# Where the low part of each weight block is subtracted: all of it on VectorE

### Which function is being tuned?

```python
def mixer_block(xn, ...):
    proj = xn @ w_in                       # 1024 x 5648
    z, xbc, dt_raw, g_b, g_c, u = jnp.split(proj, PROJ_SPLITS, axis=-1)
    xbc = jax.nn.silu(causal_depthwise_conv(xbc, ssd_conv_w) + ssd_conv_b)
    xs, bs, cs = jnp.split(xbc, ...)
    dt = jax.nn.softplus(dt_raw + dt_bias)
    y = ssd_chunked_scan(xs_h * dt_h[..., None], dt_h * a, bs, cs)   # two chunks of 128
    y = y + d_skip * xs_h
    y_ssd = gated_group_rms_norm(y, z, ssd_norm_w, N_GROUPS)
    y_sc = rms_norm(g_b * causal_depthwise_conv(g_c * u, sc_conv_w), sc_norm_w)
    return jnp.concatenate([y_ssd, y_sc], axis=-1) @ w_out           # 2048 x 1024
...
h = h + mixer_block(rms_norm(h, norm1_w), ...)
h = h + moe_block(rms_norm(h, norm2_w), ...)     # per expert: 1024 x 2048, then 1024 x 1024
return rms_norm(h, final_norm_w)
```

### What was edited?

GpSimd's `split_lo` goes, with the semaphore `lo_pool` and every wait on it. VectorE's `split_lo` waits for both high halves and subtracts all 2048 columns in one instruction, at the same places in its program. GpSimd's other work keeps its order; in its group sums a wait for its own result is added. The waits on `lo_pool` that go in the queue of loads and on TensorE stood beside waits on `lo_dve`, which stay.

```diff
@@ gpsimd
-            def split_lo(slot, ready):
-                pool.wait_ge(hi_ready, ready)
-                pool.tensor_tensor(wlo[:, slot % 2, 1024:2048], wblk[:, slot, 1024:2048],
-                                   whi[:, slot % 2, 1024:2048].bitcast(F32), ALU.subtract).then_inc(lo_pool, 1)
-            for b in range(4):
-                split_lo(b % WSLOTS, 2 * b + 2)
...
                 pool.tensor_tensor(sq_ssd[:, 4 * g, :], sq_ssd[:, 4 * g, :], sq_ssd[:, 4 * g + 1, :], ALU.add)\
                     .then_inc(g_summed, 1)
+                pool.wait_ge(g_summed, g + 1)
...
                 pool.wait_ge(bias_hi_ready, 2 * n + 2)
-                pool.wait_ge(lo_pool, LAST + 3 + n)
...
-            for n, b in enumerate(range(LAST + 2, LAST + 5)):
-                split_lo(b % WSLOTS, 2 * b + 2)
-                if n < 2:
-                    bias_lo(n)
+            for n in range(2):
+                bias_lo(n)
             pool.wait_ge(ms_ready, 2)
             pool.tensor_tensor(mix_rstd, mix_ms, power, ALU.pow).then_inc(mix_rstd_ready, 1)
             bias_lo(2)
-            for b in range(LAST + 5, BLOCKS):
-                split_lo(b % WSLOTS, 2 * b + 2)
-                bias_lo(b - LAST - 2)
+            for n in range(3, len(BIAS_PIECES)):
+                bias_lo(n)
@@ vector
             def split_lo(b):
-                dve.wait_ge(hi_ready, 2 * b + 1)
-                dve.tensor_tensor(wlo[:, b % 2, 0:1024], wblk[:, b % WSLOTS, 0:1024],
-                                  whi[:, b % 2, 0:1024].bitcast(F32), ALU.subtract).then_inc(lo_dve, 1)
+                dve.wait_ge(hi_ready, 2 * b + 2)
+                dve.tensor_tensor(wlo[:, b % 2, :], wblk[:, b % WSLOTS, :],
+                                  whi[:, b % 2, :].bitcast(F32), ALU.subtract).then_inc(lo_dve, 1)
@@ tensor, w_in_block
                     if s == 0:
                         pe.wait_ge(lo_dve, ready)
-                        pe.wait_ge(lo_pool, ready)
```

More of the change, by code:

```diff
@@ L305, in hybrid_layer @@
         lo_dve = sem("lo_dve")
-        lo_pool = sem("lo_pool")
         sc_lo_ready = sem("sc_lo_ready")
@@ L437, in _ @@
                     sp.wait_ge(lo_dve, b - WSLOTS + 1)
-                    sp.wait_ge(lo_pool, b - WSLOTS + 1)
                 w_in_block(b % WSLOTS, C_XBC + BLK * b).then_inc(wblk_full[b % WSLOTS], 16)
@@ L443, in _ @@
                     sp.wait_ge(lo_dve, q * 4 + (b - WSLOTS + 1))
-                    sp.wait_ge(lo_pool, q * 4 + (b - WSLOTS + 1))
                     w_in_block(b % WSLOTS, q * BLK + col).then_inc(wblk_full[b % WSLOTS], 16)
@@ L568, in _ @@
                            acumT[0:HEADS, :].rearrange("e (c i) -> e c i", c=TT)).then_inc(acum_stored, 16)
-            for b in range(4, 6):
-                split_lo(b % WSLOTS, 2 * b + 2)
             pool.wait_ge(acum_stored, 16)
@@ L577, in _ @@
                 .then_inc(acum_spread[1], 16)
-            for b in range(6, 12):
-                split_lo(b % WSLOTS, 2 * b + 2)
             def sc_squares(q):
@@ L591, in _ @@
             sc_squares(0)
-            for b in range(12, 16):
-                split_lo(b % WSLOTS, 2 * b + 2)
             sc_squares(1)
@@ L601, in _ @@
             with pool.Fori(2, B_TURNS) as q:
-                for b in range(8, 12):
-                    split_lo(b % WSLOTS, q * 8 + (2 * b + 2))
                 sc_squares(q)
@@ L1438, in wait_parts @@
                 pe.wait_ge(lo_dve, b + 1)
-                pe.wait_ge(lo_pool, b + 1)
             def square_sums():
```

### What did one profiled run look like?

The page is one execution under the profiler, slowest core; times in us unless marked ns, Lnnn a source line. Parts: engine busy times, 40 slices in busy tenths (PEclk is TensorE's granted clock), DMA queues, the critical chain, the costliest instruction groups (busy, mean ns, idle before and its releaser), DMA issues.

```text
span 1170.3 us, 13741 instructions
## 1 busy us (share of the span) xinstructions
PE 1091.4 (93%) x5463; PEld 543.3 (46%) x5463; DVE 367.3 (31%) x554; ACT 200.8 (17%) x289; POOL 118.3 (10%) x85
## 2 busy tenths in 40 slices
PE   6999988899999999999999999999999999998987
PEld 5999977643433333333333333333333333334342
DVE  5998995503021212121212121221212121212122
ACT  4537453301010101010101010101010101010101
POOL 3446566200000000000000000000000000000000
PEclk9999998899999999999999999999999999999998
DMA  9665559579999999999999999999999999999992
GB/s 270 222 211 180 168 193 386 235 298 422 426 427 428 428 427 427 430 427 430 428 428 428 428 428 429 430 427 430 428 429 429 428 428 430 427 430 428 427 424 91
DMA packets 56975, 441.48 MB, mean 377 GB/s; under 512 B 6384, under 2 KB 29036, under 8 KB 31788
## 3 DMA queue, kind: packets, MB, share of 16 engines
q1 hardware_dynamic: 53852, 436.80, 90.4%
q0 software_dynamic: 464, 3.69, 0.8%
q10 hardware_dynamic: 2624, 0.50, 0.3%
HBM read 439.90 MB, written 1.06 MB: 377 GB/s over the span
## 4 chain that ended last, share of the span: by engine, by line
PE 81%; DVE 13%; issue 2%; DMA 1%; ACT 1%; POOL 1%; DVEq 0%; POOLq 0%; SPq 0%; ACTq 0%
PE ps L1522 59%; PE ps L1515 6%; PE ps L1612 5%; DVE work L1207 2%; DVE work L1205 2%; PE ps L1394 2%; DVE work L1176 2%; DVE wlo L889 2%; PE ps L1574 2%; PE ps L1296 1%; PE ps L1289 1%; PE ps L1290 1%; PE ps L1429 1%; PE ps L1433 1%; PE ps L1430 1%
## 5 line engine op out<-in xcount | busy, mean ns | idle before, releaser
L1522 PE MATMUL ps<-ring,work 128*64 128x512 f32 x3056 | 690.2, 605 | 21.5 <-DVE work L1176 21.5
L1522 PEld LDWEIGHTS ps<-ring,work 128*64 128x64 f32 x3056 | 224.2, 140 | 442.5 <-issue 417.9
L1216 DVE TENSOR_TENSOR work<-work,ps 128x512 f32<-128x512 f32 x64 | 44.1, 689 | 279.0 <-PE ps L1612 279.0
L1176 DVE TENSOR_TENSOR work<-ps,n 128x256 f32<-128x256 f32 (+1 forms) x48 | 24.7, 514 | 302.8 <-PE ps L1515 302.8
L821 ACT ACTIVATE work<-work 128x512 f32<-128x512 f32 x32 | 20.2, 632 | 549.9 <-DVE work L1196 548.4
L549 POOL TENSOR_SCALAR small<-small 128x1 f32<-128x1 f32 x6 | 2.5, 421 | 940.9 <-ACT work L851 937.9
L1289 PE MATMUL ps<-xg_hi,whi 128*128 128x256 f32 x352 | 87.2, 286 | 0.5 <-ACT whi L672 0.5
L560 POOL TENSOR_TENSOR wlo<-work,whi 128x1024 fp32r<-128x1024 f32 x30 | 79.3, 2645 | 76.2 <-ACT whi L672 76.0
L1290 PE MATMUL ps<-xg_lo,whi 128*128 128x256 f32 x352 | 86.3, 283 | 0.0
L1515 PEld LDWEIGHTS ps<-work 128*128 128x128 f32 x520 | 65.7, 198 | 32.7 <-issue 32.7
L1515 PE MATMUL ps<-work 128*128 128x128 f32 x520 | 75.2, 293 | 0.7 <-DVE work L1168 0.7
(11 more groups left out here) (207 smaller groups left out, 637.1 us busy)
## 6 DMA issues: line engine op xcount, KB each, us to landing
ring<-in_w_gate_up SPq DMA_DIRECT2D x127, 2048.0 KB, 18.8
ring<-in_w_down SPq DMA_DIRECT2D x62, 2048.0 KB, 17.4
work<-in_w_in SPq DMA_DIRECT2D x22, 1024.0 KB, 5.4
work<-in_w_out SPq DMA_DIRECT2D x8, 1024.0 KB, 5.0
ring<-in_w_down SPq DMA_DIRECT2D x4, 1024.0 KB, 22.5
ring<-acum_scratch POOLq DMA_DIRECT2D x1, 2048.0 KB, 7.6
work<-in_w_gate_up SPq DMA_DIRECT2D x1, 2048.0 KB, 18.9
work<-in_x SPq DMA_DIRECT2D x2, 512.0 KB, 4.3
```

The source lines that it names most:

```text
L1176: dve.tensor_tensor(xsel[:, ks, :], ps[:, 4:6, :].rearrange("p b (k j) -> p (b k) j", j=P)[:, ks, :], spread(n2[:, ks], 2, P), ALU.mult)\
L1216: ins = dve.tensor_tensor(h[:, t, cols], h[:, t, cols], ps[:, ADD_BANKS[n], :], ALU.add)
L1522: mm = pe.matmul(ps[a * 64:a * 64 + 64, bank, :], lhs[:, a * 64:a * 64 + 64], w[a], start=first, stop=last, skip_group_check=True)
```

### What were the times without the change?

| | |
|---|---|
| median of 3 runs | 1172.18 us (1171.42 to 1172.4) |
| the profiled execution: its own time, its span | 1172.01 us, 1170.3 us |
| mean granted TensorE clock | 0.965 |
| busy: TensorE, VectorE, ScalarE, GpSimd | 1091.4, 367.3, 200.8, 118.3 us |
| chain that ended last: TensorE, VectorE | 81%, 13% |

### Did it help?

Change in run time: -0.23%.

The changed kernel took 1168.82 us, the median of 9 runs (1167.21 to 1169.77), against 1171.7 us for the kernel before in as many (1170.24 to 1172.41). The ratio is 0.9977, 95% interval 0.9968 to 0.9985: 2.9 us faster, a small gain that is clear of the noise. The profiled execution took 1168.49 us, its span 1166.9.

What follows compares the result with a forecast made beforehand. TensorE, nearly full on hi/lo splits, was taken to bound the first 230 us, expert weight streaming the rest. Terms +1.8 - 2.0 - 0.9 - 0.5 = -1.6 us gave 1170.6 us, range 1166.5 to 1174.5.

Steps and rivals of the forecast that it cites:

- the sum for the tail (-1.1 us): From last input block to first output product: +1.8 for a later split, -2.0 from xg_lo, -0.9 from the next split.
- VectorE's balance is about zero: All 30 blocks: splits take 72 us against 59.1, less what other VectorE instructions get back; balance about zero.
- The split of 2048 columns takes about 2.4 us: Each block's low part on VectorE: one full split takes two quiet halves of 1.23 us, about 2.4 us.
- +1.8 us in the tail, as VectorE now waits for the second high half: After the last input block: VectorE's split waits for the second high half, ending at about 158.4 instead of 156.6.
- xg_lo gets 2 us back: Tail: eight xg_lo instructions of 256 columns, 8.25 us beside GpSimd's split, get about 2 us back without it.
- The next split goes from 3.29 to 2.4 us: Tail, VectorE's split after xg_lo: 3.29 us becomes 2.4, so -0.9 us.
- 0.5 us from the conv stage: Conv stage, where VectorE is fullest and its halves were stretched too: an estimated gain of 0.5 us.
- The strongest way to the other side, 1177 us: In-order VectorE delays convolution and decay work, 1.2 us in about four blocks, tail's gain gone: 1177 us; slower 0.19.

### Why was the prediction right, and which of its terms were not?

The stretches below: the input blocks reach from TensorE's first product with `w_in` to its last group of low products, the tail from there to the first product of output block 2 (the third block of `w_out`), the output stage from there to the first product of the experts. Times of stretches and of single instructions are from one profiled execution of each kernel.

The main cause: GpSimd's subtraction of 1024 columns held up VectorE's instructions whose tensors all lie in SBUF, and TensorE waited for them in two stretches. Without it the input blocks took 132.11 us instead of 134.50 and the tail 24.84 instead of 26.20. With the changed kernel's GpSimd made to subtract constants that nobody uses, the time rose from 1168.8 to 1185.45 us for 26 such instructions, and from 1167.7 to 1171.3 us, the time of before, for the first eight alone. No other engine was seen to wait for the added work, and the low part still came from VectorE by one wait, so sooner delivery by one engine and one wait is not what makes the gain. The Trainium skill states the rule in "SBUF — State Buffer", section "Who interferes with whom": a VectorE instruction with two SBUF inputs contends with a GpSimd instruction that reads SBUF, and one with at most one SBUF input outside the two-port modes does not. By that rule the trace agrees: the mean of four products with both tensors in SBUF fell from 1232 ns to 683, and that of a convolution step that reads PSUM was 478 ns and stayed 477. An instruction form that reads a single tensor from SBUF and writes to SBUF, a product of 128x256 with one value for each partition, was held up as well: 885 ns fell to 350.

Point by point:

- **The forecast time, 1170.6 us (1166.5 to 1174.5), a little faster.** Measured 1168.82 against 1171.7 us, -2.9 us where -1.6 was summed up. Direction and range held; the terms did less well. That the sum for the tail (-1.1 us) came near the measured -1.36 was luck: two of its terms missed by 1.1 and 0.9 us, in opposite directions.
- **"VectorE's balance is about zero": held, a little better.** The splits grew by 12.2 us (59.1 to 71.3) and the rest shrank by 20.9.
- **"The split of 2048 columns takes about 2.4 us": held.** 2.29 us where GpSimd is quiet, 2.38 on average. The row from which it took the quiet half was misread, though: VectorE's 1.23 us at 155.43 had GpSimd's split beside it from 156.07. VectorE had started first, and it was GpSimd's half that was stretched, to 2.81 us from 2.40.
- **"+1.8 us in the tail, as VectorE now waits for the second high half": held.** From the start of the high part of output block 1 to VectorE's product that needs TensorE's last input block, 2.58 us became 4.32, +1.74. The split began 0.67 us later after the high part did (2.11 us instead of 1.44, which was set by VectorE's own work before it and not by the first high half) and took 1.06 us more. With the split in two instructions, the first of them after the first high half, the tail was 0.81 us shorter: a bit under half of the term is the wait, the rest work.
- **"xg_lo gets 2 us back": under-sized.** These eight instructions, ahead of output block 2, went from 8.25 us to 5.15, -3.1. The split's share was sized well: the one instruction beside it fell from 2.57 us to 0.47. But GpSimd's bias instruction at 174.06 stood beside the last of the eight as well, and that fell from 1.48 us to 0.47. With one subtraction of constants put back there, the eight took 7.82 us.
- **"The next split goes from 3.29 to 2.4 us": failed.** It took 3.30 us. GpSimd's bias instruction, no longer behind a split, moved from 174.06 to 172.38 and stood beside this one, which took 2.21 us when that instruction fell elsewhere. In sum the tail gave 1.74 - 3.10 + 0 = -1.36 us, where the prediction had -1.1.
- **"0.5 us from the conv stage": the term that was mis-sized most.** The input blocks took TensorE 132.11 us instead of 134.50, -2.39. Its waits there were 0.9 us for the dt chain (seven instructions on 32 columns that took 3.73 us beside GpSimd's split at 27.48, and 1.55 without it) and twice 0.5 us at 67.75 and 70.39. The first of these two came from a VectorE that was late by the dt chain and by one silu product (2.89 us instead of 0.68); the second was for GpSimd's own half of a low part, 2.7 us after the high part. From product to product the three places lost 2.4 us. The view of TensorE's waits before the change had them; I read only the busy shares of that stage.
- **The output stage: left out, and it took some back.** TensorE waited 1.66 us for the split of output block 5 instead of 0.39: that split is now on VectorE alone, behind four additions as before, and took 3.16 us beside another bias instruction instead of 1.99 for its half. For output block 7 it waited 0.57 us instead of 0.79. With half of VectorE's subtraction left out the stage was 2.5 us shorter. It rose only by 0.4 us, which I put down to the lower spell of the granted clock: it moved, though no run separates its share. Three windows, before and then after (the clock is the third number from the end):

```profile
160.00:164.00 4.00, 3.60 (x16) 2.99 (x17) 3.79 (x8) 1.69 (x5) 2.91 (x4) 1.00 0.71 261
180.00:184.00 4.00, 4.00 (x11) 3.14 (x10) 1.09 (x1) 0.00 (x0) 0.01 (x1) 0.50 0.92 377
216.00:220.00 4.00, 4.00 (x31) 3.75 (x31) 2.85 (x11) 0.72 (x3) 0.00 (x0) 1.00 0.01 4
```

```profile
160.00:164.00 4.00, 3.41 (x9) 2.64 (x10) 3.83 (x7) 1.52 (x4) 1.55 (x3) 0.60 0.32 129
180.00:184.00 4.00, 4.00 (x19) 3.34 (x18) 0.00 (x0) 1.95 (x3) 0.00 (x0) 1.00 0.97 403
216.00:220.00 4.00, 3.81 (x10) 1.85 (x10) 0.86 (x3) 1.65 (x4) 0.93 (x3) 0.50 0.53 139
```

Before, TensorE had idled 5.99 us ahead of 178.98 and then ran the first 5 us of output block 2 at 1.2 GHz, 11 products in 4 us instead of 19. After, it idled 2.69 us ahead of 160.59 and ran slow there, where it had time to spare before the next wait, and again at 216. What is left of the -3.4 us between the two spans is +1.00 before the first product and -1.05 in the experts. Eight profiled executions have 18.0 to 20.0 us in the first stretch and 937.1 to 939.8 in the last. Both go with the clock: the first is told below, and the experts take longer in the order of the time that each trace records at the lower level there, from 59.9 us (937.1) over 63.9 (937.8, the changed kernel) and 65.0 (938.8, before) to 65.9 (939.8). No run shows that the change moves either.

- **"The strongest way to the other side, 1177 us": did not come.** It assumed that delays of 1.2 us in the convolution and decay work reach TensorE. With VectorE's second half left out, the input blocks took 131.92 us against 132.11: the added work was hidden there. And the tail's gain was not gone.

### What carries over to other kernels?

Before splitting elementwise work between VectorE and GpSimd, look at where the operands of VectorE's instructions lie. If all are in SBUF, half the work on GpSimd can cost VectorE as much as it saves: here 1024 columns took 1.97 us on average with the help, and 2048 took 2.38 without it. Price the removal of a helper in each stage by the waits of the bounding engine, and look at what moves into the freed place: a small instruction that had stood in the queue behind the helper's may now collide with the very one that was to be freed.

### What was not expected of the hardware?

- The hold-up goes by what is left of GpSimd's instruction and not by the length of VectorE's. Beside a subtraction of constants that takes GpSimd 1.90 us when nothing disturbs it, a product of 0.68 us became 2.38 (+1.7) and seven instructions of 32 columns went from 1.55 to 3.21 us (+1.7), all of it in one of the seven: 0.19 us became 1.86, and it ended with GpSimd's. Beside GpSimd's split of the kernel before, 2.4 us long, the same two became 2.89 and 3.73 us (+2.2 both).
- The 16 small products ahead of the input blocks took 3.61 us in four of the eight profiled executions and 4.96 to 5.55 in the other four, whichever kernel it was, and moved TensorE's first product of the input blocks by 1 to 2 us. Where they took longer, the first seven to ten of them start about 0.43 us apart and the rest 0.22, as all do in the other four. The pace doubles where the trace's first record of the granted clock begins: at 17.4 us in the changed kernel's trace, and at 13.7 us, before the first of these products, in that of the kernel before. So by their pace the first of them ran at the lower level in those four. The windows print 1.00 for that stretch in both kinds, as they do where no record lies.
